# Eight experts in 16 blocks of 1536 and 2048 columns, with TensorE's order pipelined over all of them

### What is the reference?

```python
D_MODEL, N_EXPERTS, TOP_K, E_FF = 1024, 8, 2, 3584

def swiglu(h, w1, w3, w2):
    return (jax.nn.silu(h @ w1) * (h @ w3)) @ w2

def moe_swiglu(h, router, w1, w3, w2):
    probs = jax.nn.softmax((h @ router).astype(F32), axis=-1)
    top_p, top_i = lax.top_k(probs, TOP_K)
    top_p = top_p / jnp.sum(top_p, axis=-1, keepdims=True)
    combine = jnp.sum(jax.nn.one_hot(top_i, N_EXPERTS, dtype=F32) * top_p[..., None], axis=-2)
    out = jnp.zeros_like(h)
    for e in range(N_EXPERTS):
        out = out + combine[..., e:e + 1].astype(h.dtype) * swiglu(h, w1[e], w3[e], w2[e])
    return out
```

### What was edited?

An expert is done in two blocks, of 1536 and then 2048 columns; the 16 blocks of the eight experts are one sequence. Matmuls of w1 and w3 stream 384 columns in the first block and 512 in the second; those of w2 stream 256 as before. Gate and up get three PSUM banks each (one for each group of 32 tokens), the output keeps two, and the transposes go into the banks of the up product. A piece of w1 or w3 is now 128 rows by the block's width (0.75 MB or 1 MB), so that an expert has 46 pieces instead of 42, in the same ring of 14 places. TensorE's order is: two pieces of the next block's gate, transposes of the block before, the rest of the gate, the product of the block before with w2, then the up product. The tokens of the next expert go into a second buffer while the first is in use; they are transposed in the output's banks. `hidT` becomes a single buffer. SyncE, ScalarE and VectorE loop over the blocks unrolled. The diff, cut to its core (the branch for experts with more than 96 tokens is left out):

```diff
-SUPER = ((0, 512), (512, 1024), (1536, 1024), (2560, 1024))
-NSB = len(SUPER)
+HALVES = ((0, 1536), (1536, 2048))
+NSB = len(HALVES)
+N_ALL = NSB * NE
 PIECE = 2048
-NPC = 3 * D * E_FF // (P * PIECE)
...
+        e_silu, o = cut(o, (TG * 512,))
         assert o <= EXPERT_AT
-        heT, o = cut(EXPERT_AT, (DC, P))
-        hidT, o = cut(o, (2, TG * 256))
+        heT, o = cut(EXPERT_AT, (2, DC, P))
+        hidT, o = cut(o, (TG * 512,))
         h_tok, o = cut(o, (G, D))
         gathered, y_e = h_tok[:, 0, :], h_tok[:, 1, 0:TG * 256]
-        e_silu, o = cut(o, (TG * 256,))
-        e_hid, o = cut(o, (TG * 256,))
+        e_hid, o = cut(o, (TG * 512,))
...
-        gate_place, up_place, y_place, turn_place = (psum[:, 2 * i:2 * i + 2, :].rearrange("p a b -> p (a b)") for i in range(4))
+        gate_place, up_place = psum[:, 0:TG, :], psum[:, TG:2 * TG, :]
+        y_place = psum[:, 2 * TG:2 * TG + 2, :].rearrange("p a b -> p (a b)")
+        spread_place = psum[:, 0:2, :].rearrange("p a b -> p (a b)")
...
-        PIECE_ORDER = (("w1", 0), ("w3", 0), ("w1", 1), ("w3", 1), ("w2", 0), ("w1", 2), ("w3", 2), ("w2", 1),
-                       ("w1", 3), ("w3", 3), ("w2", 2), ("w2", 3))
-        pieces = [(kind, sb, i) for kind, sb in PIECE_ORDER for i in range(SUPER[sb][1] // 256)]
-        assert len(pieces) == NPC
-        first_piece = {at[:2]: p for p, at in reversed(list(enumerate(pieces)))}
-
-        def pieces_end(kind, sb):
-
-            return first_piece[kind, sb] + SUPER[sb][1] // 256
+        def cut_half(kind, n):
+
+            h = n % NSB
+            return [(kind, n, i) for i in range(HALVES[h][1] // 256 if kind == "w2" else DC)]
+
+        HALF_ORDER = [("w1", 0), ("w3", 0)]
+        for n in range(1, N_ALL - 1):
+            HALF_ORDER += [("w1", n), ("w2", n - 1), ("w3", n)]
+        HALF_ORDER += [("w1", N_ALL - 1), ("w3", N_ALL - 1), ("w2", N_ALL - 2), ("w2", N_ALL - 1)]
+        pieces = [at for kind, n in HALF_ORDER for at in cut_half(kind, n)]
...
-            def load_piece(p, e):
-
-                dst = piece_at(p)
-                name, s, i = pieces[p % NPC]
-                lo, width = SUPER[s]
-                if name == "w2":
+            def load_piece(q, at, e):
+
+                kind, n, i = at
+                lo, width = HALVES[n % NSB]
+                dst = piece_at(q)
+                if kind == "w2":
                     rows = bass.ds(e * E_FF + lo + 256 * i, 256)
                     src = a["moe_w2"][0].rearrange("e f n -> (e f) n")[rows, :]
-                    src = src.rearrange("(p k) n -> p k n" if width == 1024 else "(k p) n -> p k n", p=P)
+                    src = src.rearrange("(p k) n -> p k n" if width == 2048 else "(k p) n -> p k n", p=P)
                     dst = dst.rearrange("p (k n) -> p k n", k=2)
                 else:
-                    nk = PIECE // width
-                    rows = slice(P * nk * i, P * nk * (i + 1))
-                    dst = dst.rearrange("p (k n) -> p k n", k=nk)
-                    src = a["moe_" + name][0, bass.ds(e, 1), rows, lo:lo + width].rearrange("e (k p) n -> p (e k) n", p=P)
-                sp.dma_start(dst, src).then_inc(piece_landed[p % RAW], 16)
-
-            def expert_loads(it, e, e_next):
-
-                for p in range(RAW, NPC + RAW if e_next is not None else NPC):
-                    sp.wait_ge(used, count_at(it, NPC, p - RAW + 1))
-                    load_piece(p, e if p < NPC else e_next)
+                    dst = dst[:, 0:width].unsqueeze(1)
+                    src = a["moe_" + kind][0, bass.ds(e, 1), P * i:P * i + P, lo:lo + width].rearrange("e p n -> p e n")
+                sp.dma_start(dst, src).then_inc(piece_landed[q % RAW], 16)
...
+            for q in range(RAW, NPC * NE):
+                sp.wait_ge(used, q - RAW + 1)
+                load_piece(q, pieces[q], pieces[q][1] // NSB)
...
+            def gate_or_up(place, buffer, n, i, w):
+
+                width = HALVES[n % NSB][1] // 4
+                for t in range(TG):
+                    for j in range(4):
+                        last = mm(place[32 * j:32 * j + 32, t, 0:width], heT[:, buffer, i, 32 * t:32 * t + 32],
+                                  w[:, width * j:width * j + width], i == 0, i == DC - 1)
+                last.then_inc(used, 1)
...
-                pe.wait_ge(he_ready, count_at(it, 2, 2))
-                gate_up("w1", 0)
-                gate_up("w3", 0)
-                gate_up("w1", 1)
-                turn_hidden(0)
-                gate_up("w3", 1)
-                pe.wait_ge(y_taken, count_at(it, 1, 1))
-                down(0, range(2))
-                gate_up("w1", 2)
-                turn_hidden(1)
-                gate_up("w3", 2)
-                down(1, range(4))
-                gate_up("w1", 3)
-                turn_hidden(2)
-                gate_up("w3", 3)
-                down(2, range(2))
-                turn_hidden(3)
-                pe.wait_ge(esilu, count_at(it, NSB, NSB))
-                if last_one:
-                    pe.wait_ge(last_onehot, 1)
-                    for m in range(G * TG):
-                        g, t = m // TG, m % TG
-                        last = pe.transpose(gate_place[:, P * m:P * m + P], last_wide[:, g, P * t:P * t + P], ident)
-                    last.then_inc(last_turned, 1)
-                else:
-                    pe.wait_ge(gathered_in, count_at(it, 16, 16))
-                    turn_gathered()
-                down(2, range(2, 4))
-                down(3, range(4))
-
-            for it in range(NE - 1):
-                expert(it)
-            expert(NE - 1, True)
+                        at = P * (n_chunks * t + c) + 32 * j
+                        for jj in range(4):
+                            last = mm(y_place[32 * jj:32 * jj + 32, 256 * t:256 * t + 256], turned[:, at:at + 32],
+                                      w[:, D * kk + 256 * jj:D * kk + 256 * jj + 256], first and t % 2 == 0, last_chunk)
+                last.then_inc(used, 1)
+
+            def landed_piece(q):
+
+                pe.wait_ge(piece_landed[q % RAW], BLOCKS_LANDED[q % RAW] + 16 * (q // RAW + 1))
+                return piece_at(q)
+
+            def gate(n, ks):
+
+                if n and ks[0] == 0:
+                    pe.wait_ge(esilu, n)
+                for i in ks:
+                    gate_or_up(gate_place, n // NSB % 2, n, i, landed_piece(first_piece["w1", n] + i))
+
+            def up(n):
+
+                for i in range(DC):
+                    gate_or_up(up_place, n // NSB % 2, n, i, landed_piece(first_piece["w3", n] + i))
+
+            def downs(n, parts, turned):
+
+                for i in parts:
+                    down(n, i, landed_piece(first_piece["w2", n] + i), turned)
+
+            TURN_AFTER = 2
+
+            pe.wait_ge(he_ready, 2)
+            gate(0, range(DC))
+            up(0)
+            for n in range(1, N_ALL):
+                before, it = n - 1, (n - 1) // NSB
+                gate(n, range(TURN_AFTER))
+                pe.wait_ge(ehid, n)
+                turn_hidden(before)
+                if before % NSB == 0:
+                    pe.wait_ge(y_taken, it + 1)
+                    if it < NE - 1:
+                        pe.wait_ge(gathered_in, 16 * it + 16)
+                        turn_gathered((6, 7))
+                gate(n, range(TURN_AFTER, DC))
+                pe.wait_ge(ehT_taken, n)
+                if n < N_ALL - 1:
+                    if before % NSB == 0:
+                        pe.wait_ge(he_ready, 2 * it + 4)
+                    downs(before, range(HALVES[before % NSB][1] // 256), hidT)
+                up(n)
+            downs(N_ALL - 2, range(2), hidT)
+            pe.wait_ge(ehid, N_ALL)
+            turn_hidden(N_ALL - 1)
+            pe.wait_ge(esilu, N_ALL)
+            pe.wait_ge(last_onehot, 1)
+            for m in range(G * TG):
+                g, t = m // TG, m % TG
+                last = pe.transpose(spread_place[:, P * m:P * m + P], last_wide[:, g, P * t:P * t + P], ident)
+            last.then_inc(last_turned, 1)
+            downs(N_ALL - 2, range(2, HALVES[0][1] // 256), hidT)
+            pe.wait_ge(ehT_taken, N_ALL)
+            downs(N_ALL - 1, range(HALVES[1][1] // 256), e_silu)
...
+            for half in range(2):
+                take_tokens(1 + half, half, bank[5 + half], 0)
+            for n in range(N_ALL):
+                it = n // NSB
+                if n % NSB and it < NE - 1:
+                    for half in range(2):
+                        take_tokens(2 * it + 3 + half, half, bank[6 + half], (it + 1) % 2)
+                act.wait_ge(used, pieces_end("w1", n))
+                if n:
+                    act.wait_ge(ehid, n)
+                gate_silu(n)
+                if n and n % NSB == 0:
+                    act.wait_ge(used, pieces_end("w2", n - 1))
+                    if it > 1:
+                        act.wait_ge(y_stored, 64 * (it - 1))
```

(158 more changed lines are left out.)

93 lines of the change are left out of this document (23 added, 70 removed).

### Where does the old version spend its time?

One profiled execution on the slowest core, in us unless ns is written; L12 is line 12 of the kernel. 1 busy time (PEld: TensorE's weight loads), 2 busy tenths in 40 slices (PEclk: granted clock), 3 DMA queues, 4 the chain that ended last, 5 costly groups with the idle time before them and its releaser, 6 DMA issues.

```text
span 1598.7 us, 48706 instructions
## 1 busy us (share of the span) xinstructions
PE 1532.6 (96%) x22735; PEld 1137.8 (71%) x22735; DVE 408.4 (26%) x697; ACT 331.6 (21%) x560; POOL 27.5 (2%) x43
## 2 busy tenths in 40 slices
PE   7999999999999989999999999999999999999997
PEld 4976899898789779666766566766666766666664
DVE  2465444445754863000000000000000000000122
ACT  2445333334764444000000000000000000000010
POOL 0000000000010000000000000000000000000100
PEclk9999999999999999999999999999999999999999
DMA  9488397768476247999999999999999999999980
GB/s 366 162 325 311 106 356 257 268 221 294 158 261 226 74 140 278 359 400 385 362 388 387 351 391 386 368 385 389 358 398 389 345 400 386 372 396 374 395 354 28
DMA packets 157076, 501.60 MB, mean 314 GB/s; under 512 B 8991, under 2 KB 15310, under 8 KB 144590
## 3 DMA queue, kind: packets, MB, share of 16 engines
q1 hardware_dynamic: 146926, 477.96, 78.7%
q0 software_dynamic: 4560, 16.26, 2.9%
q10 hardware_dynamic: 5392, 4.28, 0.8%
HBM read 485.60 MB, written 12.87 MB: 312 GB/s over the span
## 4 chain that ended last, share of the span: by engine, by line
PE 61%; issue 2%; DVE 1%; ACT 1%; DVEq 0%; ACTq 0%
PE banks L746 58%; PE banks L1289 2%; PE banks L1240 0%; ACT hT L1396 0%; DVE ring L2069 0%; DVE arena L2273 0%; ACT arena L1750 0%; ACT L1673 0%; DVE arena L2242 0%; DVE arena L2106 0%; PE banks L1139 0%; DVE recurrent_out_low L2114 0%; DVE arena L2111 0%; DVE hT L2249 0%; DVEq L132 0%
## 5 line engine op out<-in xcount | busy, mean ns | idle before, releaser
L746 PE MATMUL banks<-pieces,arena 128*32 128x256 f32 (+1 forms) x17664 | 892.1, 364 | 25.6 <-issue 25.6
L746 PEld LDWEIGHTS banks<-pieces,arena 128*32 128x32 f32 x17664 | 580.7, 112 | 325.7 <-issue 33.5
L1701 ACT ACTIVATE arena<-banks 128x768 f32<-128x768 f32 (+1 forms) x32 | 23.4, 731 | 650.0 <-PE banks L746 650.0
L2219 DVE TENSOR_TENSOR arena<-arena,banks 128x768 f32<-128x768 f32 (+1 forms) x32 | 27.3, 854 | 456.8 <-PE banks L746 456.8
L2227 DVE COPY arena<-banks 128x768 f32<-128x768 f32 (+1 forms) x32 | 27.4, 858 | 408.2 <-PE banks L1289 408.2
L746 PE MATMUL banks<-input_high,dense_high 128*128 128x256 f32 x352 | 101.1, 287 | 0.1
L746 PE MATMUL banks<-input_low,dense_high 128*128 128x256 f32 x352 | 99.7, 283 | 0.0
L746 PE MATMUL banks<-input_high,dense_low 128*128 128x256 f32 x352 | 99.7, 283 | 0.0
L1944 DVE TENSOR_TENSOR dense_low<-ring,dense_high 128x1024 fp32r<-128x1024 f32 x66 | 79.6, 1222 | 17.2 <-ACT dense_high L1498 17.2
L746 PEld LDWEIGHTS banks<-input_high,dense_high 128*128 128x128 f32 x352 | 67.5, 192 | 8.9 <-issue 8.8
L1498 ACT CAST dense_high<-ring 128x1024 fp32r<-128x1024 f32 x66 | 68.6, 1047 | 8.4 <-PE banks L746 8.1
(11 more groups left out here) (267 smaller groups left out, 1344.3 us busy)
## 6 DMA issues: line engine op xcount, KB each, us to landing
pieces<-in_moe_w SPq DMA_DIRECT2D x336, 1024.0 KB, 7.5
ring<-in_w_ada SPq DMA_DIRECT2D x24, 2048.0 KB, 12.4
ring<-in_ffn_w SPq DMA_DIRECT2D x15, 2048.0 KB, 11.5
ring<-in_hg_w_f SPq DMA_DIRECT2D x4, 2048.0 KB, 18.3
expert_rows<-arena POOLq DMA_DIRECT2D x13, 512.0 KB, 10.5
ring<-in_mla_w_o SPq DMA_DIRECT2D x2, 2048.0 KB, 18.7
ring<-in_hg_w_i SPq DMA_DIRECT2D x2, 2048.0 KB, 7.6
ring<-in_hg_w_q SPq DMA_DIRECT2D x2, 2048.0 KB, 7.8
```

The source lines that it names most:

```text
L746: return pe.matmul(o_, lhsT=l, rhs=r, start=start, stop=stop, skip_group_check=True)
L1701: act.activation(e_silu[:, 0:width], gate_place[:, 0:width], ACT.Silu).then_inc(esilu, 1)
L2219: dve.tensor_tensor(e_hid[:, 0:width], e_silu[:, 0:width], up_place[:, 0:width], ALU.mult).then_inc(ehid, 1)
```

### How fast was the old version?

| | before |
|---|---|
| time, median of 3 (lowest, highest) | 1596.49 us (1596.27, 1602.95) |
| profiled execution: its own time, its span | 1600.53 us, 1598.7 us |
| PE (TensorE matmul) busy | 1532.6 us, 96% |
| PEld (weight load, overlaps PE) busy | 1137.8 us, 71% |
| DVE (VectorE), ACT (ScalarE) busy | 408.4 us (26%), 331.6 us (21%) |
| first and last expert matmul start | 636.8 us, 1584.4 us |
| expert matmul instructions | 17664 |
| DMA, whole span | 501.60 MB, mean 314 GB/s |
| expert pieces | 336 issues of 1024 KB |

### Did it help?

Faster: a run takes 2.9% less time than it did.

| | before | after |
|---|---|---|
| time, median | 1596.38 us (4 runs) | 1550.26 us (1549.92 to 1551.76, 4 runs) |
| ratio | | 0.9706, 95% interval 0.9677 to 0.9734 |
| span of the profiled execution | 1598.7 us | 1548.0 us |
| expert matmuls, first to last start | 636.8 to 1584.4 us | 636.6 to 1534.9 us |
| expert matmul instructions | 17664 | 11520 |

The kernel is 46 us faster. Of the 50.7 us between the two profiled spans, 49.3 lie between the first and the last expert matmul (947.6 against 898.3 us); what stands before and behind differs by 1.4 us together.

A forecast was written before the change was run, and what follows sets the result against it. TensorE was taken to set the pace in the expert stage, 948 of 1599 us. Short matmuls 43 us, wide ones 3, less 5 for late pieces, made 41 us less: 1556 us, range 1540 to 1574.

The forecast's parts named there:

- The waits for weights should be nil.: Expert stage: the ring of 14 pieces runs some 37 us ahead, no piece took over 23.5 us, so no waits.
- The short matmuls give back 5.3 us with each expert, 43 us in all.: Expert's 384 matmuls of 128 columns: 41.3 ns each with idle time against 27.3, so 5.3 us per expert, 43 for eight.
- Another 2 to 5 us from 384 and 512 columns.: Gate and up matmuls, widened: may save 0.5 to 1% of their own 256-column time, 2 to 5 us.
- 2 to 8 us given back when pieces come late.: Weight stream in the expert stage: must come faster, 390 GB/s on average, little room; late pieces cost 2 to 8 us.
- the strongest rival: Weight stream: DMA sustains only 371 GB/s, ring runs empty, kernel ends near 1607 us; slower was given 0.03.
- The transposes keep their number and price.: Transposes of hidden columns on TensorE: count and cost unchanged, 27.1 us for 162, so no gain or loss.
- VectorE's copy is hidden behind six pieces of gate.: Transposes sharing the up product's banks: six gate pieces, 11 us or more, and the w2 product precede the next up.

### Why was the prediction right, and where its terms were off?

**The main cause.** Most of the gain of 46 us is the end of a shortage of instructions on TensorE. Before, each expert began with a run of 384 short matmul instructions of 128 columns. They were used up 128 at a time in 3.7 us, while the next 128 with their weight loads came only after 5.9 to 6.2 us, because the instructions came beside a weight stream that kept the DMA engines 99% busy. TensorE stood idle for 25.6 us in the expert stage, and the 1.2 GHz clock after stops cost another 10.2. Both are zero after: a block of 128 instructions now lasts 7 us at 256 columns and 10.5 or 13.9 us at 384 or 512. Shown by three runs: a run of 360 short instructions per expert put back into the new kernel brought the time to 1592.91 us, with the stops; about as many in four separate places gave 1552.0 us, without them; and the old kernel with a quarter of its weights loaded, its TensorE program untouched, took 1564.3 us with 1.8 us idle. Over six experts in the middle of the stage, one took 119.17 us before, 114.05 with a quarter of the weights and 112.34 in the new kernel: 5.1 of the 6.8 us go with the weight stream alone. That the instructions waited for the DMA engines, and not for the memory behind them, is likely and not shown: an instruction packet took 1.0 to 1.1 us by an estimate from the queue's line, with the full stream beside it and with a quarter.

The Trainium skill, page "Runtime: NRT & Kernel Launch", section "Instruction fetch mechanics", says that instruction memory is refilled in 16 KiB blocks of 256 instructions while the current one executes, and that the cost of a block boundary is "mostly hidden". The trace agrees with the block: stops stand 128 matmuls and 128 weight loads apart, and the instruction queue of the kernel before moved 2.95 MB in 180 packets, 16.4 KB each. The new kernel has 132 packets, 48 fewer, which at 256 instructions each is the number of the 6144 matmuls and 6144 weight loads that it saves. Hidden it was with 256 columns or more, but not in the short runs, where some 6.2 us stood against 3.7; there the measurement decides.

**Faster, near 1556 us, range 1540 to 1574.** Measured 1550.26 us: right in direction and within the range. What it did not have is the cause.

**"The waits for weights should be nil."** Right. In the new kernel TensorE is busy for 860 of 860 us; before it was busy for 834.4, and none of the idle time was put to a piece of weights.

**The short matmuls give back 5.3 us with each expert, 43 us in all.** Right in size: the run put back alone cost 42.7 us. But the prediction charged 41.3 ns to each 128-column instruction as if it were its price. It isn't: spread out, they cost 0.6 ns each beyond the columns they stream, with no idle time. The 41.3 ns were the average of instructions at 27 to 29 ns, of stops, and of stretches at half clock. The sum came out because the change removed the whole run, not because the price was right; by the same rule the 2688 spread ones would have been forecast at (41.3 - 27.3) ns each, 38 us, and they cost 1.7. Nor did the prediction say why TensorE stood idle ("issue"), though the spacing of 128 instructions could be read from the timeline.

**Another 2 to 5 us from 384 and 512 columns.** Right as far as can be told. Busy time over count shows nothing (54.8 and 54.4 ns per 256 columns, against 54.6 for 256), but the groups overlap: they add up to 872.4 us in a window of 860. From start to start, the two stretches of an expert took 53.09 and 55.60 us where the price of 256-column matmuls gives 53.2 and 55.8: by this estimate some 3 us in all.

**2 to 8 us given back when pieces come late.** This term, taken at 5 us, failed, and it is the larger part of the 6 us by which the forecast was high. No piece was late (the longest took 18.0 us to land, and even 14 pieces of 0.75 MB, at 403 GB/s, last 27), though the DMA now delivers 403 GB/s on average; the 371 GB/s of one stretch before, on which the strongest rival stood (that the DMA sustains no more, which gave 1607 us), were demand and not capacity: in that stretch of 100 us TensorE stood idle for 4.1 and ran at the slow clock for a while, and used up pieces more slowly.

**The transposes keep their number and price.** The number is right (168), the price was not: in 16 turns instead of 32 they take 23.3 us instead of 28.1. These 4.8 us were put at nothing. With them, and without the 5 us for late pieces, the forecast gain of 41 us would have been 51, which is that between the two profiled spans (50.7); between the medians it is 46. Why a turn of more transposes is cheaper for each was not tried.

**VectorE's copy is hidden behind six pieces of gate.** Right: TensorE waits for nothing from 640 to 1500 us. With the blocks done in turn instead, TensorE was idle for 45.4 us, lost 10.2 more to the slow clock, and the kernel took 1606.42 us.

**What stays open.** The old kernel with a quarter of the weights is still 14 us above the new one (spans 1562.5 and 1548.0). An expert without a stop takes 113.56 us in it and 112.34 in the new kernel, some 10 us for eight: by estimate 4 to 6 of them in fewer turns of transposes, 3 in the wide matmuls, and 1 in the short ones. The idle time left is 1.8 us; the last 3 us were not separated. Nor were some 8 us of the run of short matmuls put back, beside its 28.2 us of idle time and 6.8 us of lost clock.

### What carries over to other kernels?

Idle time that the profile puts to "issue" should be looked at in the timeline: stops at a constant count of instructions were the sign of a short instruction supply here, where neither a semaphore nor a weight buffer was waited for. What counted then was instructions per microsecond over a run longer than one fetched block, while the DMA engines were full: widen the instructions of that run, or spread them among longer ones, which was worth 41 of 43 us here. A unit price taken from a group's busy plus idle time holds only while the run stays together.

### What did the runs show of the hardware?

- Instruction blocks come over a queue of the DMA engines, beside the weights (180 packets of 16.4 KB before). By the distance of the stops, a block of 256 TensorE instructions came each 5.9 to 6.2 us at a DMA share of 0.99, and in 4.85 us at 0.66, where one pair of stops shows it; at 0.39 the supply kept up with a use of 3.7 us but for 1.8 us in the whole stage.
- A stop of 1 to 2.5 us can be followed by the 1.2 GHz clock: after the stop at 761.5 us it lasted 3.5 us. In the whole stage that cost 10.2 us beside 25.6 us of idle time. With half the weights single stops still reached 2.4 us, and no clock was lost. Waits for VectorE did the same as stops for instructions: with the blocks done in turn, 10.2 us of clock were lost, behind three of seven pairs of waits of 1.9 us. The Trainium skill, page "TensorE: Matmul & The Clock Gate", section "What's actually happening", has throttled as the default state, which activity releases; the trace agrees in that the kernels without stops lost no clock.
- The weight stream held 403 GB/s over 860 us, with rows of 4 to 8 KB and no late piece.
- A matmul of 128 columns costs little more than half of one of 256 where instructions come in time: 0.6 ns more, by the time of the kernel with 2688 of them in separate places.
